# Three float32 output tiles kept, five turned into float32r halves, in a hybrid convolution and attention trunk

### What does this kernel compute?

```python
def conformer_conv(x, norm_g, w_in, b_in, dw, dw_b, ln_g, ln_b, w_out, b_out):
    h = rms_norm(x, norm_g)
    u = h @ w_in + b_in
    a, gate = jnp.split(u, 2, axis=-1)
    u = a * jax.nn.sigmoid(gate)
    u = lax.conv_general_dilated(u, dw[:, None, :], window_strides=(1,), padding=[(CONV_WIDTH - 1, 0)],
        dimension_numbers=("NWC", "WIO", "NWC"), feature_group_count=D_MODEL) + dw_b
    u = jax.nn.silu(layer_norm(u, ln_g, ln_b))
    return u @ w_out + b_out

def sq_relu_mlp(x, norm_g, w_up, w_down):
    h = rms_norm(x, norm_g)
    return jnp.square(jax.nn.relu(h @ w_up)) @ w_down

# per layer: x = x + conformer_conv(x, ...)  or  x = x + swa_sink_attention(x, ...)
#            x = x + sq_relu_mlp(x, ...)
```

### What was edited?

`PLAIN_OUT = 3` keeps output tiles 0 to 2 of the convolution as plain matmuls and makes tiles 3 to 7 split ones; chunk 9 holds tile 2 and tile 3, and only its second half is split. The normalized operand gets a two-part copy `YS`, which lies where the convolution's diagonals were: ScalarE writes the upper parts, VectorE the lower parts of blocks 0 to 5, GpSimd those of 6 and 7. Weight chunks 9 and 10 are split during convolution tiles 6 and 7, chunk 11 behind tile 7; their transfers are issued earlier, behind the stacks of tiles 3 and 4. The residual of a split tile takes two VectorE instructions in place of one. Chunks 12 and 13, the first of the MLP, are split later in the output tiles than before.

At the start the input and chunk 0 come in three parts in place of four, and chunk 1 in two halves (gate, then value). At the end the last chunk comes in two halves, and one of the two output transfers is issued by ScalarE.

```diff
@@ -60,7 +60,9 @@
 
 
 PLAIN_IN = 3
-SPLIT = list(range(PLAIN_IN, C_OUT)) + list(range(C_UP0, C_Q))
+PLAIN_OUT = 3
+C_HALF = C_OUT + PLAIN_OUT // 2
+SPLIT = list(range(PLAIN_IN, C_OUT)) + list(range(C_HALF, C_Q))
 NTH_SPLIT = {c: n for n, c in enumerate(SPLIT)}
...
-FIRST_PARTS = 4
+FIRST_PARTS = (0, 2, 4)
 SPLIT_AT = {1: 3, 2: 4, 3: 5, 4: 6, 5: 7}
 FIRST_CHUNKS = 4
-BEHIND_STACK = (1, 1, 1, 1, 1, 1, 0, 1)
+BEHIND_STACK = (1, 1, 2, 2, 1, 0, 0, 1)
 
 
 FILL_NORM = 8
+YS_DVE = 6
...
-    released = list(range(PLAIN_IN, C_OUT + 2)) + [C_UP0, C_OUT + 2, C_UP0 + 1, C_OUT + 3] + list(range(C_UP0 + 2, C_Q))
+    released = list(range(PLAIN_IN, C_OUT)) + [C_OUT + 2, C_OUT + 3, C_OUT, C_HALF] + list(range(C_UP0, C_Q))
...
         DG = [sb(f"diag{s}", [P, GROUPS, SHIFTS, QUARTER]) for s in range(STACK_RING)]
+        after_diagonals = base[0]
+        base[0] = diagonals_at
+        YS = sb("conv_split", [P, KT, 2, W], F32R)
+        assert base[0] <= after_diagonals
+        base[0] = after_diagonals
         TG = sb("gate_scaled", [P, WU])
         SG = sb("gate", [P, WU])
...
+        def split_part(c, tile):
+
+            return tile[:].rearrange("p (k n) -> p k n", k=KT)[:, :, P:2 * P] if c == C_HALF else tile[:]
...
         def _(sp):
-            part = CHUNK // FIRST_PARTS
-            for q in range(FIRST_PARTS):
-                ks = slice(q * KT // FIRST_PARTS, (q + 1) * KT // FIRST_PARTS)
-                sp.dma_start(XIN[:, ks, :], x_t[:, ks, :]).then_inc(x_landed[q], 16)
-                sp.dma_start(raw(0)[:, q * part:(q + 1) * part],
-                             w_all[0][:, q * part:(q + 1) * part]).then_inc(first_landed[q], 16)
+            for q, (k0, k1) in enumerate(zip(FIRST_PARTS, FIRST_PARTS[1:] + (KT,))):
+                sp.dma_start(XIN[:, k0:k1, :], x_t[:, k0:k1, :]).then_inc(x_landed[q], 16)
+                sp.dma_start(raw(0)[:, k0 * PAIR:k1 * PAIR],
+                             w_all[0][:, k0 * PAIR:k1 * PAIR]).then_inc(first_landed[q], 16)
...
                 elif before in NTH_SPLIT and PLACE[c] < RAW_RING:
+                    if before == C_HALF:
+                        sp.wait_ge(tile_mm, used(before) - 1)
                     sp.wait_ge(*split_of(before))
...
-            chunk(1)
+            for j, landed_by in ((1, gate_landed), (0, w_landed[PLACE[1]])):
+                cols = slice(j * CHUNK // 2, (j + 1) * CHUNK // 2)
+                sp.dma_start(raw(1)[:, cols], w_all[1][:, cols]).then_inc(landed_by, 16)
...
-            for c in range(c, CHUNKS):
+            for c in range(c, CHUNKS - 1):
                 chunk(c)
+            c = CHUNKS - 1
+            sp.wait_ge(tile_mm, used(BEFORE[c]))
+            for kk, landed_by in enumerate((w_landed[PLACE[c]], last_landed)):
+                cols = slice(kk * WIDE, (kk + 1) * WIDE)
+                sp.dma_start(raw(c)[:, cols], w_all[c][:, cols]).then_inc(landed_by, 16)
             sp.wait_ge(y_done, 1)
             sp.dma_start(out[0:OWN, 0:WIDE // 2], OUT[0:OWN, :]).then_inc(out_done, 16)
-            sp.dma_start(out[0:OWN, WIDE // 2:WIDE], OUT[OWN:P, :]).then_inc(out_done, 16)
...
-                return raw(c)[:].rearrange("p (k n) -> p k n", k=KT)
+                if c == 1:
+                    return raw(c)[:].rearrange("p (j k n) -> p k j n", j=2, k=KT)
+                return raw(c)[:].rearrange("p (k j n) -> p k j n", k=KT, j=2)
...
+                    if c == CHUNKS - 1 and kk == KW - 1:
+                        pe.wait_ge(last_landed, 16)
...
+                    if 2 * i + j < PLAIN_OUT:
+                        landed(pe, c)
+                        plain_tile(c, j, banks[j], Y, W)
+                        continue
+                    pe.wait_ge(*split_of(c))
+                    for k in range(KT):
+                        if 2 * i + j == PLAIN_OUT:
+                            if k < YS_DVE:
+                                pe.wait_ge(ys_lo, k + 1)
+                            else:
+                                pe.wait_ge(ys_lo_last, k + 1 - YS_DVE)
+                        mm = split_product(banks[j], c, j, k, YS[:, k], k == 0, k == KT - 1)
+                    mm.then_inc(tile_mm, 1)
...
-                act.activation(hi_of(c)[:], raw(c)[:], ACT.Copy).then_inc(w_hi_done, 1)
+                act.activation(split_part(c, hi_of(c)), split_part(c, raw(c)), ACT.Copy).then_inc(w_hi_done, 1)
...
                 if m == LN_FIRST + LAG:
+                    hi_of_chunk(C_HALF)
+                    hi_of_chunk(C_OUT + 2)
                     act.wait_ge(mean_mm, 1)
                     act.activation(MU[:], PS[6][:, 0:W], ACT.Copy, scale=1.0 / (LN_FIRST * P)).then_inc(mean_done, 1)
                 if m == KT - 1:
                     shifted_copies(act, m, range(SHIFTS // 2))
+            hi_of_chunk(C_OUT + 3)
+            for e in range(LN_FIRST, KT - 1):
+                deviation_square(e)
             act.preload_act_table(ACT.Sqrt)
-            for e in range(LN_FIRST, KT):
-                deviation_square(e)
+            deviation_square(KT - 1)
...
+            for k in range(KT):
+                act.wait_ge(silu_done, k + 1)
+                act.activation(YS[:, k, 0, :], Y[:, k, :], ACT.Copy).then_inc(ys_hi, 1)
+
             act.wait_ge(ysq_sum, KT - 2)
             act.wait_ge(var_mm, 1)
             for k in range(KT):
-                if k in (2, 4):
-                    hi_of_chunk(C_UP0 + k // 2 - 1)
+                if k in (4, 5):
...
+            act.wait_ge(y_done, 1)
+            act.dma_start(out[0:OWN, WIDE // 2:WIDE], OUT[OWN:P, :]).then_inc(out_done, 16)
...
+                if c == C_HALF:
+                    if part == 0:
+                        dve.wait_ge(w_hi_done, NTH_SPLIT[c] + 1)
+                        dve.tensor_tensor(out=split_part(c, lo_of(c)), in0=split_part(c, raw(c)),
+                                          in1=split_part(c, hi_of(c)).bitcast(F32),
+                                          op=ALU.subtract).then_inc(split_of(c)[0], 1)
+                    return
...
+                    lo_part(C_OUT + 2, 1, 2)
                 dve.wait_ge(tile_mm, 2 * m + 2)
                 if m:
                     dve.wait_ge(u_done, m)
@@ -1037,9 +1094,13 @@
                                     PS[6][0:HEADS, 0:WINDOW]).then_inc(rows_done, 1)
                 if m in SPLIT_AT:
                     lo_of_chunk(SPLIT_AT[m])
+                if m == KT - 2:
+                    lo_of_chunk(C_HALF)
+                    lo_part(C_OUT + 2, 0, 2)
                 if m >= LAG and m - LAG != LN_FIRST:
                     conv_tile(m - LAG)
             conv_tile(KT - 2)
+            lo_of_chunk(C_OUT + 3)
             conv_tile(KT - 1)
             dve.wait_ge(rest_done, 1)
             dve.wait_ge(var_mm, 1)
@@ -1051,18 +1112,43 @@
                 dve.wait_ge(yd_done, m + 1)
                 dve.tensor_tensor(out=Y[:, m, :], in0=PS[5][:, 0:W], in1=Y[:, m, :], op=ALU.mult).then_inc(yn_done, 1)
 
-            for k in range(KT):
+            def residual(k):
                 bank = PS[k % 4]
-                if k in (3, 5):
-                    lo_of_chunk(C_UP0 + (k - 3) // 2)
                 dve.wait_ge(tile_mm, 2 * C_OUT + k + 1)
-                dve.scalar_tensor_tensor(out=x_tile(k), in0=bank[:, 0:W], scalar=par("b_out", k), in1=x_tile(k),
-                                         op0=ALU.add, op1=ALU.add).then_inc(x_done, 1)
+                first = dve.scalar_tensor_tensor(out=x_tile(k), in0=bank[:, 0:W], scalar=par("b_out", k),
+                                                 in1=x_tile(k), op0=ALU.add, op1=ALU.add)
+                if k < PLAIN_OUT:
+                    first.then_inc(x_done, 1)
+                    return
+                step(dve, first)
+                dve.tensor_tensor(out=x_tile(k), in0=bank[:, W:2 * W], in1=x_tile(k), op=ALU.add).then_inc(x_done, 1)
+
+            def up_operand_low(k):
                 dve.wait_ge(a_hi, k + 1)
                 dve.scalar_tensor_tensor(out=A[:, k, 1, :], in0=x_tile(k), scalar=par("mlp_g", k),
                                          in1=A[:, k, 0, :].bitcast(F32), op0=ALU.mult,
                                          op1=ALU.subtract).then_inc(a_lo, 1)
 
+            residual(0)
+            residual(1)
+            for k in range(YS_DVE):
+                dve.wait_ge(ys_hi, k + 1)
+                dve.tensor_tensor(out=YS[:, k, 1, :], in0=Y[:, k, :], in1=YS[:, k, 0, :].bitcast(F32),
+                                  op=ALU.subtract).then_inc(ys_lo, 1)
+            up_operand_low(0)
+            up_operand_low(1)
+            for k in (2, 3, 4):
+                residual(k)
+                up_operand_low(k)
+            lo_of_chunk(C_UP0)
+            residual(5)
+            residual(6)
+            up_operand_low(5)
+            up_operand_low(6)
+            lo_part(C_UP0 + 1, 0, 2)
+            residual(7)
+            up_operand_low(7)
+            lo_part(C_UP0 + 1, 1, 2)
...
```

(48 more changed lines are left out.)

### What does the profiler show before the change?

One profiled execution on the slowest core, in us unless ns is written; L12 is line 12 of the kernel. 1 busy time (PEld: TensorE's weight loads), 2 busy tenths in 40 slices (PEclk: granted clock), 3 DMA queues, 4 the chain that ended last, 5 costly groups with the idle time before them and its releaser, 6 DMA issues.

```text
span 353.4 us, 6026 instructions; the slowest of 8 cores (348.8 to 353.4 us)
## 1 busy us (share of the span) xinstructions
PE 335.6 (95%) x2444; PEld 274.5 (78%) x2444; DVE 180.9 (51%) x299; ACT 149.7 (42%) x254; POOL 81.4 (23%) x92
## 2 busy tenths in 40 slices
PE   0999999989999999999999999999999999999984
PEld 0998888877999999999999999999768633333321
DVE  1575765225467998889887574755257300101000
ACT  2533433327446666666673646453238513111000
POOL 0054264535001684444453001010110000000000
PEclk9999999999999999999999999999999999999999
DMA  7959969549999999976985958565999999999991
GB/s 150 331 174 206 287 207 229 156 130 268 317 352 346 343 349 334 343 238 178 293 300 213 318 198 247 199 240 207 296 318 345 338 337 345 345 349 345 339 311 52
DMA packets 20091, 96.06 MB, mean 272 GB/s; under 512 B 2352, under 2 KB 8416, under 8 KB 9312
## 3 DMA queue, kind: packets, MB, share of 16 engines
q1 hardware_dynamic: 18256, 94.23, 81.7%
q10 hardware_dynamic: 1776, 1.42, 2.1%
q0 software_dynamic: 32, 0.02, 0.0%
HBM read 91.78 MB, written 0.29 MB: 261 GB/s over the span
## 4 chain that ended last, share of the span: by engine, by line
PE 86%; DMA 11%; DVE 1%; issue 0%; ACT 0%; SPq 0%; DVEq 0%
PE bank L451 34%; PE bank L453 15%; PE bank L428 13%; PE bank L467 11%; DMA w_raw<-in_w_all 9%; PE bank L479 6%; DMA w_raw_in_hi<-in_w_all 2%; PE bank L674 1%; PE bank L651 1%; PE bank L680 1%; PE bank L700 0%; PE bank L644 0%; DVE bank L1049 0%; PE bank L619 0%; PE bank L532 0%
## 5 line engine op out<-in xcount | busy, mean ns | idle before, releaser
L952 DVE TENSOR_TENSOR w_lo<-w_raw,w_hi 128x1024 fp32r<-128x1024 f32 x74 | 92.2, 1274 | 28.3 <-ACT w_hi L736 28.2
L736 ACT ACTIVATE w_hi<-w_raw 128x2048 fp32r<-128x2048 f32 x37 | 70.6, 1909 | 19.8 <-PE bank L453 17.3
L451 PE MATMUL bank<-operand,w_hi 128*128 128x384 f32 x256 | 73.8, 363 | 0.0
L451 PE MATMUL bank<-hidden,w_hi 128*128 128x384 f32 x256 | 73.5, 360 | 0.0
L453 PE MATMUL bank<-hidden,w_lo 128*128 128x192 f32 x256 | 64.4, 251 | 0.0
L453 PE MATMUL bank<-operand,w_lo 128*128 128x192 f32 x256 | 64.0, 250 | 0.0
L453 PEld LDWEIGHTS bank<-hidden,w_lo 128*128 128x128 f32 x256 | 49.1, 192 | 0.0
L453 PEld LDWEIGHTS bank<-operand,w_lo 128*128 128x128 f32 x256 | 48.9, 191 | 0.0
L451 PEld LDWEIGHTS bank<-hidden,w_hi 128*128 128x128 f32 x256 | 48.1, 188 | 0.0
L451 PEld LDWEIGHTS bank<-operand,w_hi 128*128 128x128 f32 x256 | 48.0, 188 | 0.0
L1250 POOL TENSOR_TENSOR hidden<-relu_squared,hidden 128x192 fp32r<-128x192 f32 x32 | 32.7, 1033 | 59.9 <-ACT hidden L809 59.9
(11 more groups left out here) (198 smaller groups left out, 389.7 us busy)
## 6 DMA issues: line engine op xcount, KB each, us to landing
w_raw<-in_w_all SPq DMA_DIRECT2D x68, 1024.0 KB, 11.9
w_raw_in_lo<-in_w_all SPq DMA_DIRECT2D x7, 1024.0 KB, 18.2
w_raw_in_hi<-in_w_all SPq DMA_DIRECT2D x7, 1024.0 KB, 15.7
stack<-glu SPq DMA_DIRECT2D x30, 110.0 KB, 3.6
w_raw_in_residual<-in_w_all SPq DMA_DIRECT2D x2, 1024.0 KB, 23.8
w_raw_in_hi<-in_w_all SPq DMA_DIRECT2D x4, 256.0 KB, 7.8
residual<-in_x_t SPq DMA_DIRECT2D x4, 222.0 KB, 8.0
squares<-bias_scratch ACTq DMA_DIRECT2D x2, 384.0 KB, 9.9
```

What stands on the lines that cost most here:

```text
L451: pe.matmul(bank[:, 0:2 * width], wh[:, kk, js], operand.rearrange("p h t -> p (h t)"), start=start, stop=False)
L736: act.activation(hi_of(c)[:], raw(c)[:], ACT.Copy).then_inc(w_hi_done, 1)
L952: ins = dve.tensor_tensor(out=lo_of(c)[:, cols], in0=raw(c)[:, cols], in1=hi_of(c)[:, cols].bitcast(F32), op=ALU.subtract)
```

### How long did it take before?

| what | before |
|---|---|
| median time | 355.08 us (353.94 to 355.47) |
| profiled execution: time / span | 355.2 us / 353.4 us |
| cores, span | 348.8 to 353.4 us |
| TensorE busy | 335.6 us, 95% of the span |
| VectorE / ScalarE / GpSimd busy | 180.9 / 149.7 / 81.4 us |
| chain that ended last, by engine | PE 86%, DMA 11%, DVE 1% |
| weight split on ScalarE (128x2048) | 1909 ns for one |
| weight rest on VectorE (128x1024, two for a chunk) | 1274 ns for one |
| activation to float32r on ScalarE (128x192) | 353 ns for one |
| difference of two float32 operands into float32r on GpSimd (128x192) | 1029 ns for one |

### Did it help?

Change in run time: +1.0%.

The changed kernel takes 358.48 us (median of six runs) where the kernel before takes 354.25 us beside it: a ratio of 1.0101, with a 95% interval of 1.0082 to 1.0121. It is slower by 1%.

What follows compares the result with a forecast made beforehand. The prediction took TensorE to bound the kernel where the change acts. Savings of 1.3 us (output tiles, after waits), 1.5 us (end) and 0.7 us (start) sum to 3.5 us, 355.1 to 351.6 us, range 349.6 to 353.9 us.

Steps and rivals of the forecast that it cites:

- The cheaper product: Convolution's output tiles: 40 split products at 0.287 us in place of 0.329 us take 1.7 us from the path.
- the added work lies on the other engines: Convolution tiles: splits of chunks 9 to 11 cost ScalarE about 1.9 us and VectorE 2.5 us per whole chunk, off TensorE.
- The rival: Entry to the MLP: VectorE and ScalarE fall behind, giving 357.5 us; chance of slower by over 0.5% was 0.08.
- the allowance of 0.4 us: Entry to the MLP: waits allowed for VectorE's rests and longer residuals, leaving 1.3 us of the 1.7 us saved.
- The ends: Finer transfers at start and end of the kernel: 0.7 us saved at the start, 1.5 us at the end.
- The halved last chunk: Kernel end: about half of TensorE's 1.94 us behind the last landing stays, 1.0 us less.
- The output's second transfer: Kernel end: the second output transfer leaves up to 0.5 us earlier on its own queue.

### Why was the prediction wrong?

It forecast 351.6 us (349.6 to 353.9), faster; measured were 358.48 us, 1% slower.

- **The cheaper product: right, slightly over-sized.** Forecast was that five output tiles in float32r halves save 1.7 us. Measured between the LayerNorm's reciprocal and the attention: 1.53 us, on a core that gained (0.65 us ahead, then 2.18 us) and on the slowest (7.20 us behind, then 5.67 us).
- **The step that failed: "the added work lies on the other engines".** The prediction counted 1.9 us of ScalarE and 2.5 us of VectorE for each weight chunk split during convolution tiles 6 and 7, and took them as free because those engines had idle time there. It counted their work and not what they hold up in program order: it never asked when chunk 10 lands and what stands behind its split. Behind it stand the LayerNorm's mean, the gate and the value of tile 7 and so the copy of the last stack, the shifted copies of tile 7 that the last convolution taps read. Chunk 10 landed late on five of eight cores: ScalarE waited 1.8 to 3.6 us for it, and TensorE stood 3.2 to 3.9 us before the last taps where it had stood 0.4 to 1.0 us. This is the main cause of the measured outcome. With the same transfers and the same amount of work, but chunk 10 split only behind tile 7 (and chunk 11 behind the LayerNorm's squares), the kernel took 0.9971 of the time before (0.9947 to 0.9996), and five cores stood 0.26 to 0.54 us; with the splits where the change has them, and the old transfers at both ends, it took 1.0074 (1.0047 to 1.01) on the same chip. The kernel before with the finer transfers at both ends alone took 0.9966, so of that distance of 0.0103 about 0.0069, 2.5 us of 357, belongs to the place of the split, if the two gains simply add up. A smaller part is the work itself: on the three cores where chunk 10 was in time TensorE still stood 1.2 to 1.3 us, 0.8 us more, as VectorE had half of chunk 10's rest between tile 7's gate and value.
- **What was not in the sum at all: the clock.** On the slowest core TensorE had a granted clock of 0.64 over the 4.3 us behind its stand, and on all five late cores the last taps took 4.2 to 4.5 us in place of 2.81 us. It makes the wait half as dear again.
- **Also missing: what the early transfers do to the stacks.** Weight chunks 9 to 11 share a queue with the copies of the stacks. With the split of chunk 10 out of the way, three of eight cores still stood before tile 6's taps, 2.15 to 3.15 us, and the kernel (0.9971) was no better than with both ends alone (0.9966): the cheaper products gave nothing on balance. Sent one to three tiles earlier with no split output tile, the transfers gave 1.0031 (0.9984 to 1.0078), no measurable cost, and no core stood over 0.52 us there. So the early transfers alone do not make the stacks late; the late stacks appear where split tiles come with them, and how the two are linked is open. With split tiles, both ends and the old transfer order one execution took 352.48 us beside 353.57 to 355.25 us, and the spans of single cores averaged 349.3 us beside 351.1 us: near the forecast gain, but without an interval.
- **The metric.** The prediction reasoned on one core. Three cores came out near what it said: they ended at 347.2 to 348.5 us, 3.0 to 5.2 us less than before. The time is that of the slowest of eight, and a transfer that is late on some cores is late for the kernel.
- **The rival looked at the wrong place.** It feared VectorE at the entry to the MLP and named 357.5 us for that case. The time came out 1 us from this by chance, for no core of the changed kernel shows a wait of TensorE there; the allowance of 0.4 us was not needed. Only with the splits of chunks 9 to 11 put off behind tile 7 and later did TensorE stand 0.19 and 0.33 us there.
- **The ends: right in kind, over-sized.** Forecast were 0.7 us at the start and 1.5 us at the end; alone they gave 0.0034 x 357.07 = 1.2 us. The forecast of 2.2 us was about twice that. The halved last chunk was to leave half of TensorE's last 1.94 us behind the last landing. With both ends changed alone, TensorE on seven of eight cores waited instead for the chunk before and worked 3.65 us behind that; on one it worked 1.08 us behind the last half. The output's second transfer saved 0.2 us and not 0.5 (core 0 ends 3.2 us after its last VectorE instruction, before 3.4 us). At the start one core in the changed kernel's profile, the slowest, was 3 us late, as the third part of chunk 0 landed at 14.5 us; with the same ends alone no core was late there (first taps at 27.8 to 30.6 us).

The whole change took 1.010 on one chip, and its two parts multiply to 1.004 on another; whether the remaining 0.006 is the chip or an interplay of an early start with late landings was not settled.

### What carries over to other kernels?

Before work that reads a transfer is put into an engine's idle time, ask when that transfer lands at its latest on any core and what stands behind the work in the engine's program; an in-order engine passes the wait on to all of it. Put such work behind the last instruction that feeds the bottleneck engine, even where it has to run later, and leave the transfers that feed that engine ahead of those that do not. When the metric is the slowest of several cores, look at all of them: the change here made three cores 3 to 5 us faster and the kernel 4 us slower.

### What did the runs show of the hardware?

In the changed kernel a stand of 3.1 us was followed by a granted clock of 0.64 over the next 4.3 us; one of 1.20 us was not. A late stack on its five late cores therefore had a second price of 1.4 to 1.7 us. The length of the stand alone does not decide it. In two of the variants, a stand of 1.80 us (the first row) was followed by a granted clock of 0.61, and one of 2.97 us (the second) by the full clock. The columns are the stretch and its length, the busy time of TensorE, its weight loads, VectorE, ScalarE and GpSimd, the granted clock, the DMA share and GB/s:

```profile
78.37:82.80 4.43, 4.43 (x65) 3.59 (x65) 1.30 (x1) 0.56 (x1) 2.13 (x3) 0.61 0.72 254
76.86:79.70 2.84, 2.84 (x65) 2.46 (x65) 0.00 (x0) 0.00 (x0) 0.65 (x2) 1.00 0.25 42
```

The first is core 6 of the kernel with chunk 10 sent one place earlier, the second core 7 of the one with chunk 10 split behind tile 7. What decides between them was not looked into.

VectorE and GpSimd held each other up. On core 7 the rest of half a chunk on VectorE (128x1024, two operands in SBUF) took 2.49 us beside GpSimd's diagonals, where the other half, which began before GpSimd's work, took 1.23 us, and GpSimd's mask that followed took 1.64 us where it took 0.66 us before the change; on core 0 it was 2.30 and 1.65 us. This is most of the 0.8 us by which `glu`, the product that the last stack is copied from, is late even on cores where chunk 10 landed in time (2.27 us after the start of the taps before it, where it was 1.50 us). The Trainium skill, page "SBUF — State Buffer", section "SBUF: two separate sides", says that the two engines share a pair of ports as an exclusive lock, held for a whole instruction; by that rule the trace agrees, as each instruction is longer by about what was left of the other's.

From 25 to 75 us of the changed kernel the 16 DMA engines of core 0 moved 235 GB/s on average, though busy over 90% in most of that stretch; late in the kernel, with weight chunks alone, those of core 1 moved 342 to 349 GB/s in most of the profile's slices. A chunk that was issued in that stretch took 8.2 us in the median to land on core 0 and 10.3 us on core 1, a stack's copy 4.6 and 5.9 us; the 8.20 us that a stack's copy took in the kernel with the old ends fit the same crowd.
